# An MoE encoder block: expert results summed in PSUM expert by expert, weights in nine equal slots

## The diff under test

The ring has seven buffers, and two more (`extra`, which holds the attention's tiles before) join it for the experts: nine equal slots, taken in turn by the matrices in their order of use. The routing weights of an expert's slots (`slot_w`, 128 tokens x 64 places, twice side by side) are made by VectorE for each expert and transposed together with its hidden values. The combine of expert e-2 stands where its result was transposed: eight matmuls with 64 rows (one half of the partitions each) multiply the result with the transposed weights and add up in four PSUM banks over all 32 experts. The result is no longer transposed, stored and transposed again; after the last expert the four banks are added to x. Partition p holds channels 4p to 4p+3 and 512+4p to 512+4p+3, so every weight matrix, bias and gain whose rows are channels comes in two halves. The loops over experts have eight steps ahead and six in one round. The projection of branch A is begun ahead of the last head's transposes.

```diff
-RING = 6
+RING = 7
+NSLOT = RING + 2
 RW = 4096
+HEAD, UNROLL = 8, 6
+ROUNDS = (NE - HEAD) // UNROLL
 
...
+def plan_slots():
+
+
+    slot, landing, last = {}, {}, {}
+    count = [0] * NSLOT
+    mixer = weight_items()
+    experts = expert_items()
+    begin = 0
+    order = list(range(RING))
+
+    def take(it, s):
+        before = last.get(s)
+        count[s] += 16 * transfers(it)
+        slot[it], landing[it] = s, count[s]
+        last[s] = it
+        return before
+
+    before = {}
+    for l in range(DEPTH):
+        end = mixer.index(("out", l, 1)) + 1
+        mine = mixer[begin:end]
+        begin = end
+        for n, it in enumerate(mine):
+            before[it] = take(it, order[n % RING])
+        rest = [order[(len(mine) + n) % RING] for n in range(RING)]
+        table = rest[0:3] + [RING, RING + 1] + rest[3:]
+        for q, (k, e) in enumerate(experts):
+            before[(k, l, e)] = take((k, l, e), table[q % NSLOT])
+        first = len(experts) % NSLOT
+        order = [table[(first + n) % NSLOT] for n in range(NSLOT)]
+        order = [x for x in order if x < RING]
+    return slot, landing, before
 
...
+GU, ACC, HID, DOWN = 0, 2, 6, 7
...
+        extra = sb("extra", [P, 2, RW])
...
         def rows_8p(w):
 
-            return w.rearrange("(p c) n -> p c n", p=P)
+            return w.rearrange("(h p j) n -> p h j n", h=2, p=P)
 
...
-                first = index[("wg", l, 0)]
-                while n < first + 6:
+                while n <= items.index(("out", l, 1)):
                     stream(n)
                     n += 1
-                full_wait(sp, ("S", l, NH - 1))
-                sp.dma_start(third_gate.rearrange("p (c n) -> p c n", c=DC), expert_src("wg", l, 2)).then_inc(s_third[0], 16)
-                if l:
-                    sp.wait_ge(s_ud, NE * (l - 1) + 3)
-                sp.dma_start(third_up.rearrange("p (c n) -> p c n", c=DC), expert_src("wu", l, 2)).then_inc(s_third[1], 16)
-                full_wait(sp, ("H2", l, 3))
-                src = expert_src("wg", l, 3)
-                for half in range(2):
-                    sp.dma_start(fourth_gate[half], src[:, half * DC // 2:(half + 1) * DC // 2, :]).then_inc(s_fourth, 16)
-
-                first += 6
-                while n < first + 6:
-                    stream(n)
-                    n += 1
-                with sp.Fori(2, NE // 2 - 1) as i:
-                    for j in range(6):
-                        k, _, e0 = items[first + j]
-                        e0 -= 2
-                        sp.wait_ge(used((k, l, e0))[0], i * 2 + (NE * l + e0 - 1))
-                        s = (first + j) % RING
-                        sp.dma_start(ring[:, s, :].rearrange("p (c n) -> p c n", c=4 if k == "wd" else DC),
-                                     expert_src(k, l, i * 2 + e0)).then_inc(landed[s], 16)
-                n = first + 6 * (NE // 2 - 2)
-                while n <= index[("wd", l, NE - 1)]:
-                    stream(n)
-                    n += 1
+                for q in range(2 * NSLOT):
+                    stream_expert(l, q)
+                with sp.Fori(0, ROUNDS) as i:
+                    for j in range(3 * UNROLL):
+                        k, e0 = experts_order[2 * NSLOT + j]
+                        it = (k, l, e0)
+                        done, value = used(slot_before[it])
+                        sp.wait_ge(done, i * UNROLL + value)
+                        sp.dma_start(expert_dst(k, buffer(it)), expert_src(k, l, i * UNROLL + e0)).then_inc(landed[slot[it]], 16)
+                for q in range(2 * NSLOT + 3 * UNROLL * ROUNDS, 3 * NE):
...
-                def store(row, e, j, s_done, s_stored, bias=0):
-                    first = act.value_load(row, min_val=0, max_val=SLOTS)
-                    act.wait_ge(s_done, e + 1)
-                    act.wait_ge(s_stored, e + bias)
-                    act.activation(ys[:, :, bass.ds(first, W)].rearrange("p (j u) s -> p u j s", j=2),
-                                   bank[6 + j][:, :].rearrange("p (u j s) -> p u j s", u=4, j=2),
-                                   ACT.Copy).then_inc(s_stored, 1)
...
             def result(e, j, s_done, s_copied):
                 dve.wait_ge(s_done, e + 1)
-                dve.tensor_copy(yb[:, j], bank[4 + j][:, :]).then_inc(s_copied, 1)
+                dve.tensor_copy(yb[:, j].rearrange("p (j q) -> p j q", j=4),
+                                bank[DOWN][:, :].rearrange("p (q j) -> p j q", j=4)).then_inc(s_copied, 1)
+
+            def slot_weights(e, j, b, s_ready):
+
+                places = iota[:, b * W:(b + 1) * W].unsqueeze(1).to_broadcast([P, 2, W])
+                for t in range(TT):
+                    at = lambda r: rt[:, r, t * NE + e:t * NE + e + 1] if isinstance(e, int) else rt[:, r, bass.ds(e + t * NE, 1)]
+                    ins = dve.tensor_scalar(slot_w[:, j, t].rearrange("p (u s) -> p u s", u=2), places, at(RANK), at(WEIGHT),
+                                            ALU.is_equal, ALU.mult)
+                ins.then_inc(s_ready, 1)
 
...
+                dve.wait_ge(s_cb, NE * (l + 1))
+                for cc in range(DC):
+                    dve.scalar_tensor_tensor(xT[:, cc, :], bank[ACC + cc // 2][:, (cc % 2) * T:(cc % 2 + 1) * T],
+                                             mod[:, l, 5, cc:cc + 1], xT[:, cc, :], ALU.mult, ALU.add).then_inc(s_x2, 1)
...
             def hidden_T(j, s):
+
                 for v in range(2):
-                    ins = pe.transpose(bank[2 + j][:, v * P:(v + 1) * P], hs[:, j, v * P:(v + 1) * P], ident)
+                    pe.transpose(bank[HID][:, v * P:(v + 1) * P], hs[:, j, v * P:(v + 1) * P], ident)
+                for t in range(TT):
+                    ins = pe.transpose(bank[HID][:, (2 + t) * P:(3 + t) * P], slot_w[:, j, t], ident)
                 ins.then_inc(s, 1)
 
...
-            def result_T(j, s):
-                for u in range(4):
-                    ins = pe.transpose(bank[6 + j][:, u * P:(u + 1) * P], yb[:, j, u * P:(u + 1) * P], ident)
+            def combine(j, s, first, last):
+
+                for k in range(4):
+                    for half in range(2):
+                        cc = 4 * half + k
+                        rows = slice(64 * half, 64 * half + 64)
+                        ins = pe.matmul(bank[ACC + cc // 2][:, (cc % 2) * T:(cc % 2 + 1) * T], yb[rows, j, k * P:(k + 1) * P],
+                                        hx[rows, j, 2 * P:2 * P + T], start=(first and cc % 2 == 0), stop=last,
+                                        skip_group_check=True)
                 ins.then_inc(s, 1)
-
-            def expert(l, i, j):
-
-
-                e = i * 2 + j
-                n = e + NE * l
-                known = isinstance(i, int)
-
-                def weights(k, e, i, j):
-
-                    if known and e == 2 and k != "wd":
-                        pe.wait_ge(s_third[k == "wu"], 16 * (l + 1))
-                        return third_up[:, :] if k == "wu" else third_gate
-                    if known and e == 3 and k == "wg":
-                        pe.wait_ge(s_fourth, 32 * (l + 1))
-                        return fourth_gate
-
-                    it = index[(k, l, e if known else 4 + j - (k == "wd"))]
-                    pe.wait_ge(landed[it % RING], (0 if known else (i - 2) * 16) + 16 * (it // RING + 1))
-                    return ring[:, it % RING, :]
-
-                if not known or e < NE:
-                    pe.wait_ge(s_xb, n + 1)
-                    for g in range(2):
-                        gate_up(g, weights(("wg", "wu")[g], e, i, j), bank[j], xblk[:, j], (s_gd, s_ud)[g])
-                if known and e == 1:
-                    pe.wait_ge(s_hb, n)
-                    hidden_T(0, s_hd)
-                if not known or e >= 2:
-                    pe.wait_ge(s_yc, n - 1)
-                    if not known or e >= 4:
-                        pe.wait_ge(s_ys, n - 3)
-                    result_T(j, s_yt)
-                if not known or 1 <= e <= NE:
-                    pe.wait_ge(s_hx, n)
-                    down(weights("wd", e - 1, i, j), 1 - j, s_yd)
-                if not known or 1 <= e < NE:
-                    pe.wait_ge(s_hb, n + 1)
-                    hidden_T(j, s_hd)
 
             def experts(l):
                 begin(("MOE", l))
                 pe.wait_ge(s_arow, (4, ADA_BATCHES)[l])
-                for e in range(4):
-                    expert(l, e // 2, e % 2)
-                with pe.Fori(2, NE // 2) as i:
-                    for j in range(2):
-                        expert(l, i, j)
+
+                def weights(k, e, more):
+                    it = (k, l, e)
+                    weights_wait(pe, it, more)
+                    return buffer(it)
+
+                def expert(e, i):
+
+
+                    j = e % 2
+                    more, later = (0, 0) if i is None else (i * 32, i * UNROLL)
+                    n = later + (e + NE * l)
```

(192 more changed lines are left out.)

210 lines of the change are left out of this document (83 added, 127 removed).

## The program it belongs to

```python
for l in range(DEPTH):                       # 2
    mod = (cond @ w_ada[l] + b_ada[l])[:, None, :]
    sh1, sc1, gt1, sh2, sc2, gt2 = jnp.split(mod, 6, axis=-1)
    h = modulate(rms_norm(x, g_mix[l]), sh1, sc1)
    x = x + gt1 * hybrid_mixer(h, w_in[l], ..., w_pa[l], w_pb[l], w_out[l], pos, row, col)
    h = modulate(rms_norm(x, g_ffn[l]), sh2, sc2)
    x = x + gt2 * grouped_moe(h, w_router, w_gate[l], w_up[l], w_down[l])

# grouped_moe: probs = softmax(h @ w_router); the best of 4 groups of experts, its top 2,
# weights normalised to sum 1; for each expert e and the tokens that chose it:
#     y = (silu(xblk @ w_gate[e]) * (xblk @ w_up[e])) @ w_down[e]
# and out[token] += weight * y
```

## Where the time went without the edit

| what | before |
|---|---|
| median of 3 runs | 1540.85 us (1540.1 to 1541.01) |
| the profiled execution | 1539.88 us, span 1538.1 us |
| TensorE busy, share of the span | 1351.1 us, 88% |
| VectorE, ScalarE busy | 374.9 us (24%), 261.8 us (17%) |
| HBM read, mean rate | 507.81 MB, 331 GB/s |
| one VectorE operation on 128x256 from PSUM (L1144) | 421 ns |
| one VectorE copy of 128x512 from PSUM (L1150) | 691 ns |

### Profiler output for the unedited kernel

The page is one execution under the profiler, slowest core; times in us unless marked ns, Lnnn a source line. Parts: engine busy times, 40 slices in busy tenths (PEclk is TensorE's granted clock), DMA queues, the critical chain, the costliest instruction groups (busy, mean ns, idle before and its releaser), DMA issues.

```text
span 1538.1 us, 21022 instructions
## 1 busy us (share of the span) xinstructions
PE 1351.1 (88%) x8404; PEld 848.6 (55%) x8404; DVE 374.9 (24%) x1053; ACT 261.8 (17%) x555; POOL 43.5 (3%) x86
## 2 busy tenths in 40 slices
PE   6999999999877877887699999999997888778886
PEld 4546789755444444444475577995544444444446
DVE  1585521511110101011137642252110101101012
ACT  2244510211100001000123443021110100001011
POOL 0000000000000000000000000000000000000000
PEclk9999999999999999999899999999999999999998
DMA  9867764499999999999926574365999999999990
GB/s 371 323 253 278 295 265 151 178 365 410 424 421 420 424 420 425 421 421 423 401 76 270 219 278 160 117 266 209 361 426 418 426 420 422 423 420 424 422 377 29
DMA packets 87442, 509.62 MB, mean 331 GB/s; under 512 B 7904, under 2 KB 10720, under 8 KB 64608
## 3 DMA queue, kind: packets, MB, share of 16 engines
q1 hardware_dynamic: 85360, 507.83, 81.6%
q10 hardware_dynamic: 2032, 1.10, 0.2%
HBM read 507.81 MB, written 1.05 MB: 331 GB/s over the span
## 4 chain that ended last, share of the span: by engine, by line
PE 52%; DMA 41%; DVE 3%; issue 2%; ACT 1%; SPq 0%; DVEq 0%; ACTq 0%
DMA ring<-in_w_down_dram 40%; PE bank L1500 9%; PE bank L1482 7%; PE bank L1289 7%; PE bank L1362 7%; PE bank L1397 4%; PE bank L1378 4%; PE bank L1603 2%; PE bank L1462 2%; PE bank L1234 1%; PE bank L1327 1%; PE bank L1345 1%; PE bank L1242 1%; PE bank L1266 1%; PE bank L1316 1%
## 5 line engine op out<-in xcount | busy, mean ns | idle before, releaser
L1482 PE MATMUL bank<-ring,work 128*64 128x256 f32 x3904 | 445.0, 382 | 96.3 <-DMA ring<-in_w_up_dram 54.7
L1482 PEld LDWEIGHTS bank<-ring,work 128*64 128x64 f32 x3904 | 284.7, 137 | 243.0 <-DMA ring<-in_w_up_dram 76.4
L1500 PE MATMUL bank<-ring,work 128*64 128x512 f32 x1024 | 233.8, 598 | 44.1 <-DMA ring<-in_w_down_dram 43.0
L1144 DVE SCALAR_TENSOR_TENSOR work<-work,bank 128x256 f32<-128x256 f32 x64 | 26.9, 421 | 568.2 <-ACT work L811 568.2
L1500 PEld LDWEIGHTS bank<-ring,work 128*64 128x64 f32 x1024 | 73.1, 136 | 162.9 <-issue 135.3
L1289 PE MATMUL bank<-ring,hT 128*128 128x512 f32 (+1 forms) x320 | 128.4, 561 | 1.3 <-ACT hT L695 1.3
L1362 PE MATMUL bank<-hT,ring 128*128 128x256 f32 x512 | 119.3, 387 | 0.0
L811 ACT ACTIVATE work<-bank 128x256 f32<-128x256 f32 x64 | 24.6, 384 | 524.2 <-PE bank L1482 524.2
L1362 PEld LDWEIGHTS bank<-hT,ring 128*128 128x128 f32 x512 | 97.2, 195 | 13.2 <-issue 0.7
L1150 DVE COPY work<-bank 128x512 f32<-128x512 f32 x64 | 44.3, 691 | 233.0 <-PE bank L1500 233.0
L1289 PEld LDWEIGHTS bank<-ring,hT 128*128 128x128 f32 x320 | 61.2, 193 | 66.5 <-issue 62.4
(11 more groups left out here) (176 smaller groups left out, 947.1 us busy)
## 6 DMA issues: line engine op xcount, KB each, us to landing
ring<-in_w_down_dram SPq DMA_DIRECT2D x64, 2048.0 KB, 25.9
ring<-in_w_up_dram SPq DMA_DIRECT2D x62, 2048.0 KB, 25.9
ring<-in_w_gate_dram SPq DMA_DIRECT2D x60, 2048.0 KB, 25.8
ring<-in_w_ada_dram SPq DMA_DIRECT2D x24, 2048.0 KB, 12.9
ring<-in_w_in_dram SPq DMA_DIRECT2D x16, 2048.0 KB, 12.5
ring<-in_w_out_dram SPq DMA_DIRECT2D x4, 2048.0 KB, 16.0
ring<-in_w_pa_dram SPq DMA_DIRECT2D x2, 2048.0 KB, 13.2
ring<-in_w_pb_dram SPq DMA_DIRECT2D x2, 2048.0 KB, 10.2
```

What stands on the lines that cost most here:

```text
L1482: ins = pe.matmul(dst[64 * half:64 * half + 64, g * 256:g * 256 + 256], xb[:, cc, :], chunk(cc)[:, half * 256:half * 256 + 256], start=(cc ...
L1500: ins = pe.matmul(bank[4 + j][64 * out_half:64 * out_half + 64, :], hx[:, j, v * P + 64 * half:v * P + 64 * half + 64], wv[:, m, out_half ...
```

## On the chip

The kernel now needs 2.3% less time.

The changed kernel takes 1504.7 us (1503.27 to 1508.41), the kernel before 1540.47 us in the same series: a ratio of 0.9772, 95% interval 0.9754 to 0.9790, so about 36 us faster. The spans of the two profiled executions, 1538.1 and 1503.1 us, differ by 35.0 us.

A forecast was written before the change was run, and what follows sets the result against it. The weight stream was taken to bound the expert stage. Tails 45 us in all, ramp about 4 us a layer, transposes and earlier projection some 2 us a layer: 57 us, giving 1484 us, range 1464 to 1508.

The forecast's parts named there:

- The tail should shrink by 22.3 us in each layer, from 28.7 to 6.4 us: Behind the last down product: result transposes, copies and weighted sum leave; one copy, one combine and eight x updates remain.
- the forecast's 28.7 us: Old second-layer tail, from the last down product (1501.73) to 1530.44; the first layer's was taken to be as long.
- The bytes don't change, so the stream keeps its length, 87 matrices at 4.98 us: Expert stage: nine of 96 matrices can lie ready in both kernels; streaming the other 87 takes 433 us.
- Nine equal slots shorten the ramp by about 4 us a layer: Expert weight stream: equal slots should shorten its ramp by about 4 us a layer.
- TensorE's added work is free, as 13.9 us for an expert stay under the stream's 14.9: Expert stage: combine and transposes raise TensorE from 12.0 to 13.9 us an expert, 446 us for 32; little is lost.
- 141 ns reckoned from the scores: Combine matmuls: score matmuls of that shape take 141 ns a record with overlapping row halves, so 16 records cost 2.3 us.
- the strongest rival: Combine's row halves don't overlap: TensorE needs 15.4 us an expert, 492 us a layer; no own chance, slower overall 0.05.
- Fewer transposes ahead and the earlier projection give 2 us a layer: Two groups of transposes and the earlier projection were to give some 2 us a layer.

## Review

### Why the forecast direction held and some 21 us of the gain are missing

The main cause of the outcome is the tail behind the last expert. The weights of the experts have all been used by then, and TensorE, VectorE and ScalarE had transposed, copied and summed all results one after the other. In the changed kernel the sum is complete 2 us after the last result copy. The two tails went from 34.5 and 36.4 us to 18.2 and 12.9 us. That is 39.8 us less, more than the whole gain of 35.0 us between the profiled executions, as the rest of the kernel takes some 5 us longer. That this work lay on the path in both layers is shown by leaving three quarters of the old sum out: without its 24 matmuls a layer both tails were 11.5 us shorter than in the same kernel with them (14.7 and 18.9 us against 26.2 and 30.4 us).

1. *The tail should shrink by 22.3 us in each layer, from 28.7 to 6.4 us.* In the second layer it shrank by 23.5 us. In the first it shrank by 16.3 us: the 6.4 us were one copy, one combine and the updates of x, and a wait for which the sum had no term came on top. Between the last expert and the next norm lies the code for experts with more than 64 tokens. TensorE jumps over it and then stands still, 5.34 us (of which 1.1 us are needed in any case) and again 3.19 us. In each of these gaps a 16 KB block of instructions is loaded beside the next layer's weights. Behind the gaps the mean granted clock is 0.60 and 0.63, and the next mean square takes 6.92 us instead of 3.81. With TensorE's part of that code taken out, the first tail is 7.7 us and the time 1495.24 us, so the code is the cause; that the blocks are what TensorE waits for is concluded from their place in the gaps. The Trainium skill says, on the page "Runtime: NRT & Kernel Launch", section "Instruction fetch mechanics", that a taken branch whose target is not in the current window of instructions forces a DMA fetch before execution can go on. The trace agrees for the first gap, which has such a transfer between 760 and 762 us and ends at 764.13 us; the second gap has a transfer too, but no jump.

   The kernel before had paid the same in both of its tails (6.05 and 3.33 us of waiting, transposes of 6.11 and 6.54 instead of 3.70 us), so the change did not bring the wait in. In the second layer it took the wait away: two blocks of instructions move between 1490.9 and 1496.4 us, TensorE waits there for the updates of x anyhow, and the tail is 12.9 us with the code and without. So the forecast's 28.7 us held some 6 us of wait and lower clock that it took for the work of the tail, and its nearness in the second layer is in part luck: with that code gone from the old kernel too, the tails differ by 18.5 us (26.2 and 7.7) and 17.5 us (30.4 and 12.9).

2. *The bytes don't change, so the stream keeps its length, 87 matrices at 4.98 us.* This step failed. In the new channel order a partition's rows of w_gate and w_up lie in two places of HBM and not in one: 8 KB runs in place of 16 KB. The rate of the full stream fell from 421-422 to 418 GB/s. With 16 KB runs put back in the changed kernel the rate was 421 GB/s and the stages 447.0 and 447.4 us instead of 451.3 and 451.4; with 8 KB runs alone in the old kernel the rate was 418 GB/s and the stages 453.3 instead of 448.8 and 449.1. So it is the runs, not the nine slots or the busier engines, and they cost 4 to 4.5 us a layer, 8 to 9 us in all by the stages; the times of the kernels differ by some 8 us in the old kernel and by 5.4 us in the changed one. The Trainium skill, on the page "DMA: Bandwidth & Descriptors", section "Why small descriptors are slow (HBM only)", gives a fixed cost of about 3 cycles for each packet of 32-byte beats; by that an estimate for two thirds of the bytes at 8 instead of 16 KB is 0.4%. The runs here show 0.7 to 0.9%, about twice that.

3. *Nine equal slots shorten the ramp by about 4 us a layer.* No row had given this size. With whole rows the stages are 1.6 to 1.8 us shorter than in the old kernel with the fallback's code removed as well, and the slower stream covered it. The ramp itself came near the forecast: from the start of the first layer's stage to the up matmuls of its last expert these two kernels take 431.4 us (305.28 to 736.67) and 434.8 us (303.16 to 737.97), 3.4 us less. From there to the end of the stage the changed kernel takes 15.6 us and the old one 14.0, so that 1.6 us are lost again behind the last up matrix, where two combines of 2.0 us stand in place of two groups of transposes of 0.66 us. How much of the 3.4 us is the slots and how much the rest of the new order was not tried apart.

4. *TensorE's added work is free, as 13.9 us for an expert stay under the stream's 14.9.* This held while the stream runs, but not behind the last up matrix, as said under 3. The 16 combine records of an expert take 2.0 us (127.8 us for 1024, 125 ns each, against 141 ns reckoned from the scores): the two row halves overlap, and the strongest rival, 233 ns each and about 1582 us, did not come. TensorE is busy 53.78 of 60 us in the steady part, 13.5 us of the 15.05 us that an expert's 6.29 MB take at 418 GB/s. The stream still bounds the stage: the old kernel, with TensorE at the lower load and the same 8 KB runs, took 453.3 us, the changed one 451.3 us.

5. *Fewer transposes ahead and the earlier projection give 2 us a layer.* No row had given this size either. They gave nothing to speak of: the first expert starts 1.3 us later, and the second layer's mixer and routing take 1.1 us less. In the first layer the router's matmuls begin 0.4 us earlier, and the gather of the tokens and what follows it is 0.5 us shorter. But the routing's small matmuls take 0.9 us longer, as there are more of them, and the 14 matmuls behind them, which are there to keep the clock up, take 2.98 us at a mean granted clock of 0.56, where the old kernel has 1.68 us at 1.00; why the clock fell there is open.

In sum: 57 us were forecast and 35 to 36 us came. Of the difference, 5 us are the tails (6 us too little in the first layer, 1 us too much in the second), 12.5 us the expert stages (4.5 us longer in all, where 8 us less were forecast), and 4 us the start and the mixers (4 us forecast, nothing came).

### What to carry to other kernels

Where a stage is bound by a stream of weights, work that waits for the whole stage belongs inside it, step by step, as long as the engine's time for a step stays under the stream's; what comes back is the tail, nothing else. Before the layout of channels is changed, look at what it does to the length of the runs of the largest transfers: 1% of a full stream of 430 us is 4 us a layer. And look at what lies in the program behind a serial tail: code that was only jumped over cost 10.5 us of an 18.2 us tail here.

### What was not expected of the hardware

- Code that never runs cost 13 us of 1541 (ratio 0.9919, 0.9902 to 0.9935) in the old kernel and 9.5 us in the changed one. In each of its gaps one 16 KB transfer of instructions moves, some 2 to 4 us ahead of the gap's end. Beyond what the work around it needs, a gap lasts 3.2 to 5.9 us where the weights keep the queues full, and 3.2 us at the end of the kernel, where the queues are empty.
- The second gap, 3.19 us in the middle of the 32 records of the mean square, has no jump in it; it went with the same code. Why it was there is open.
- A halt of some 5 us ahead of the mean square was followed by a mean granted clock of 0.60 in the next window, and with the second halt 3.8 us of work took 6.9 us; without the halts the clock was 1.00 all through.
- Runs of 8 KB instead of 16 KB for two thirds of the bytes lowered the rate of a full stream from 421-422 to 418 GB/s.
